# Moving the second norm, the load of y and the up pairs' combinations in a hybrid decoder layer

## The diff under test

It does five things. (1) In the first up pair ScalarE copies e1 out, makes the t6 halves and copies c12 out before the second norm's logarithms, and TensorE's third norm sum moves from between p3 and p4 to behind p7. (2) The load of y moves from between the first and the second set of keys to behind the fourth. (3) The combinations f1, d, f2 and f3 of every up pair run on VectorE, in line with its other work. (4) At the end TensorE sums the first group's squares after a quarter of the second group's last product. (5) At the end ScalarE takes square, logarithm and exponential of one group after the other, and VectorE's additions and multiplications alternate in halves of a group.

```diff
--- before.py
+++ after.py
@@ -247,7 +247,7 @@
                       first=["ga", "p5", "gb", "p1", "p3", "p4", "p7", "p2", "p6"])
         fu_act = Steps(sem("fu_act"), ["e5", "e1", "c12", "e4", "c21", "sqa", "sqb"])
         fu_dve = Steps(sem("fu_dve"), ["ga", "c11", "ra", "c22", "rb", "gb"])
-        fu_pool = Steps(sem("fu_pool"), ["f1", "d", "f2", "f3"])
+        fu_sum = Steps(sem("fu_sum"), ["f1", "d", "f2", "f3"])
         S_ORDER = ("s5", "s1", "s7", "s2", "s6")
         us_raw, us_hi, us_lo = sem("us_raw"), sem("us_hi"), sem("us_lo")
         ut_g, ut_raw, ut_sum, ut_hi, ut_lo = (sem(f"ut_{x}") for x in ("g", "raw", "sum", "hi", "lo"))
@@ -900,11 +900,11 @@
                     load_keys(pages, s)
                 if r == 0:
                     load_nc(1)
-                    sp.wait_ge(y_stored, 16 * (NC + 1))
-                    sp.dma_start(YT, y_dram[:, :, C:C + TT]).then_inc(y_in, 16)
                 if r == 1:
                     sp.wait_ge(tt_done, tt_upto[3 * HN - 1])
                     load_nc(2)
+            sp.wait_ge(y_stored, 16 * (NC + 1))
+            sp.dma_start(YT, y_dram[:, :, C:C + TT]).then_inc(y_in, 16)
             for r in range(HP):
                 pages = pages_of(r)
                 if r == 0:
@@ -1554,8 +1554,6 @@
                 product(n, "p1", SSUM["s1"], 2)
                 pe.wait_ge(fu_act.sem, fu_act.after(n, "e5"))
                 product(n, "p3", half(WUP[0], 0), 1, more=True)
-                if n == 0:
-                    pe_norm(pe, 1, (2,))
                 if n:
                     pe.wait_ge(w_split[1], V_FF0 + n + (PV_RW - V_BR0 + 1))
                     pe.wait_ge(fu_act.sem, fu_act.after(n - 1, "c21"))
@@ -1563,6 +1561,8 @@
                 s_wait(n, "s7")
                 pe.wait_ge(fu_act.sem, fu_act.after(n, "e1"))
                 product(n, "p7", SSUM["s7"], 2, more=True)
+                if n == 0:
+                    pe_norm(pe, 1, (2,))
                 s_wait(n, "s2")
                 pe.wait_ge(fu_act.sem, fu_act.after(n, "e4"))
                 product(n, "p2", SSUM["s2"], 3, more=True)
@@ -1607,9 +1607,10 @@
             pe.wait_ge(w_split[1], PAIRS - PV_FILL)
             pe.wait_ge(evac[1], PAIRS - 1 - PV_FILL)
             pe_end(0, 0, KT)
-            pe_end(1, 0, KT)
+            pe_end(1, 0, KT // 4)
             pe.wait_ge(evac[0], PAIRS - PV_FILL)
             pe_end_sum(0)
+            pe_end(1, KT // 4, KT)
             pe_end(2, 0, KT // 2)
             pe_end_sum(1)
             pe_end(2, KT // 2, KT)
@@ -1981,13 +1982,15 @@
                     t_high("t2", 2)
                     t_high("t2", 3)
                     s_high(0, "s6")
-                    act_rms(act, 1)
+                keep(n, "e1", e_keep[:, 1], 2, "p1")
+                if n == 0:
                     for k in range(KH):
                         t_high("t6", k)
-                keep(n, "e1", e_keep[:, 1], 2, "p1")
                 if n >= 2:
                     act.wait_ge(ra_st[n % 2], 16 * (n // 2))
                 keep(n, "c12", RA[n % 2][:, G:2 * G], 1, "p3")
+                if n == 0:
+                    act_rms(act, 1)
                 if more:
                     a1_high(n + 1)
                     s_high(n + 1, "s5")
@@ -2047,15 +2050,10 @@
                 part = rstd[:, g * G:(g + 1) * G]
                 act.activation(part, part, ACT.Exp, scale=-0.5).then_inc(rms_ready[2], 1)
 
-            end_square(0)
-            end_square(1)
-            end_log(0)
-            end_exp(0, 1)
-            end_log(1)
-            end_square(2)
-            end_exp(1, 3)
-            end_log(2)
-            end_exp(2, 5)
+            for g in range(NG):
+                end_square(g)
+                end_log(g)
+                end_exp(g, 2 * g + 1)
 
         @block.vector
         def _(dve):
@@ -2632,7 +2630,15 @@
                 raw = FSC[c % 2][1][k][:, 0:TS]
                 dve.tensor_tensor(raw, raw.bitcast(F32), FSC[c % 2][0][k][:, 0:TS], ALU.subtract).then_inc(ff_ready, 1)
 
+            def combine(n, name, dst, a, b, op, step=None):
+                if step is not None:
+                    dve.wait_ge(fu_act.sem, fu_act.after(n, step))
+                else:
+                    dve.wait_ge(fu_sum.sem, fu_sum.after(n, "d"))
+                fu_sum.done(dve.tensor_tensor(dst, a, b, op), name)
+
             dve.sem_inc(fu_dve.sem, 1)
+            dve.sem_inc(fu_sum.sem, 1)
             dve.wait_ge(unit_done, 2 * V_FF0)
             s_sum(0, "s7")
             s_sum(0, "s2")
@@ -2673,8 +2679,12 @@
                     s_sum(n + 1, "s6")
                 else:
                     a_low(N_UP, 0)
+                e5, e1, e4 = (e_keep[:, i] for i in range(3))
+                combine(n, "f1", e1, e1, RA[n % 2][:, G:2 * G], ALU.add, "c12")
+                combine(n, "d", e5, e4, e5, ALU.subtract, "e4")
+                combine(n, "f2", e1, e1, e5, ALU.add)
                 dve.wait_ge(fu_pe.sem, fu_pe.after(n, "p7"))
-                dve.wait_ge(fu_pool.sem, fu_pool.after(n, "d"))
+                dve.wait_ge(fu_sum.sem, fu_sum.after(n, "d"))
                 fu_dve.done(dve.tensor_tensor(RA[n % 2][:, 0:G], PS[:, 2, 0:G], e_keep[:, 0], ALU.add), "c11")
                 rectified(n, "ra", RA[n % 2], "c11")
                 if more:
@@ -2686,8 +2696,10 @@
                     dve.sem_inc(evac[0], N_UP)
                     for k in range(KT // 2):
                         ff_low(0, k)
+                dve.wait_ge(fu_sum.sem, fu_sum.after(n, "f2"))
+                combine(n, "f3", e1, e1, RB[n % 2][:, 0:G], ALU.subtract, "c21")
                 dve.wait_ge(fu_pe.sem, fu_pe.after(n, "p6"))
-                dve.wait_ge(fu_pool.sem, fu_pool.after(n, "f3"))
+                dve.wait_ge(fu_sum.sem, fu_sum.after(n, "f3"))
                 if n >= 2:
                     dve.wait_ge(rb_st[n % 2], 16 * (n // 2))
                 fu_dve.done(dve.tensor_tensor(RB[n % 2][:, G:2 * G], PS[:, 4, 0:G], e_keep[:, 1], ALU.add), "c22")
@@ -2738,11 +2750,12 @@
                                              norms[2][2][:, at], ALU.mult, ALU.mult).then_inc(out_made, 1)
 
             end_add(0)
+            end_normed(0, 2, range(KT // 2))
             end_add(1)
-            end_normed(0, 2, range(KT // 2))
+            end_normed(0, 2, range(KT // 2, KT))
+            end_normed(1, 4, range(KT // 2))
             end_add(2)
-            end_normed(0, 2, range(KT // 2, KT))
-            end_normed(1, 4, range(KT))
+            end_normed(1, 4, range(KT // 2, KT))
             end_normed(2, 6, range(KT))
 
         @block.gpsimd
@@ -2807,22 +2820,6 @@
             for k in range(3):
                 pool.wait_ge(evac[(KH + k) % 2], (KH + k) // 2 + (V_OUT0 - PV_FILL + 1))
                 pool.tensor_tensor(t7_raw[k], XT[:, KH + k, 0:G], XT[:, KH + k, G:2 * G], ALU.add).then_inc(ut_sum7, 1)
-
-            def combine(n, name, dst, a, b, op, step=None):
-                if step is not None:
-                    pool.wait_ge(fu_act.sem, fu_act.after(n, step))
-                else:
-                    pool.wait_ge(fu_pool.sem, fu_pool.after(n, "d"))
-                fu_pool.done(pool.tensor_tensor(dst, a, b, op), name)
-
-            pool.sem_inc(fu_pool.sem, 1)
-            for n in range(N_UP):
-                e5, e1, e4 = (e_keep[:, i] for i in range(3))
-                combine(n, "f1", e1, e1, RA[n % 2][:, G:2 * G], ALU.add, "c12")
-                combine(n, "d", e5, e4, e5, ALU.subtract, "e4")
-                combine(n, "f2", e1, e1, e5, ALU.add)
-                pool.wait_ge(fu_pool.sem, fu_pool.after(n, "f2"))
-                combine(n, "f3", e1, e1, RB[n % 2][:, 0:G], ALU.subtract, "c21")
 
 
 # ---- launch: one core; the host lays inputs and outputs out, and nothing else
```

## The program it belongs to

```python
merged = sigmoid(g_r) * (o_r @ w_br_rwkv) + sigmoid(g_f) * (o_f @ w_br_fox)
x = x + merged @ w_out
h2 = rms_norm(x, norm_ffn)                                  # the second norm
x = x + square(relu(h2 @ w_ffn_up)) @ w_ffn_down            # 1024 -> 4096 -> 1024
y = rms_norm(x, norm_final)                                 # the third norm
# o_r comes from the RWKV-7 recurrence, o_f from softmax attention over
# the prompt, and over paged keys and values (8 pages of 128) for each decode row
```

## Where the time went without the edit

| | |
|---|---|
| median of 3 runs | 2009.09 us (2006.95 to 2010.04) |
| the profiled execution | 2012.01 us, span 2009.9 us |
| TensorE (PE) busy | 1932.3 us, 96% of the span |
| VectorE (DVE) busy | 1146.3 us, 57% |
| ScalarE (ACT) busy | 707.2 us, 35% |
| GpSimd (POOL) busy | 272.1 us, 14% |

### Its profile

The page is one execution under the profiler, slowest core; times in us unless marked ns, Lnnn a source line. Parts: engine busy times, 40 slices in busy tenths (PEclk is TensorE's granted clock), DMA queues, the critical chain, the costliest instruction groups (busy, mean ns, idle before and its releaser), DMA issues.

```text
span 2009.9 us, 40418 instructions
## 1 busy us (share of the span) xinstructions
PE 1932.3 (96%) x16234; PEld 1789.5 (89%) x16234; DVE 1146.3 (57%) x1810; ACT 707.2 (35%) x1183; POOL 272.1 (14%) x244
## 2 busy tenths in 40 slices
PE   7999999999999998999899999999999999999997
PEld 7997579999999998975667999999999999999996
DVE  6556766656666665336877654867667543233334
ACT  5114433322333333144546533644344431111113
POOL 0000112222222221221110000112122100000000
PEclk9999999999999998999999999999999999999999
DMA  4212812222233325566464641042333352223212
GB/s 178 84 42 88 292 32 52 61 60 52 61 83 104 103 78 147 166 208 210 164 206 153 218 137 53 23 127 86 117 96 97 116 192 95 85 84 96 84 42 86
DMA packets 122218, 224.13 MB, mean 112 GB/s; under 512 B 64006, under 2 KB 67366, under 8 KB 120758
## 3 DMA queue, kind: packets, MB, share of 16 engines
q1 hardware_dynamic: 119766, 213.49, 33.9%
q10 hardware_dynamic: 2304, 8.50, 1.3%
HBM read 167.00 MB, written 54.96 MB: 110 GB/s over the span
## 4 chain that ended last, share of the span: by engine, by line
PE 69%; issue 14%; DVE 8%; DMA 2%; ACT 2%; SPq 2%; POOL 1%; DVEq 0%; ACTq 0%; POOLq 0%
PE ps L349 27%; PE ps L1517 10%; PE ps L1527 6%; PE ps L441 5%; PE ps L443 4%; PE ps L442 4%; PE ps L1138 2%; PE ps L1139 1%; PE ps L1169 1%; DMA normed<-in_kp 1%; SPq L892 1%; SPq L886 1%; DVE arena L2197 1%; DMA normed<-in_vp 1%; DVE arena L2190 1%
## 5 line engine op out<-in xcount | busy, mean ns | idle before, releaser
L349 PE MATMUL ps<-ff_tiles_a,wb_split 128*128 128x350 f32 (+1 forms) x1422 | 231.4, 323 | 0.6 <-DVE ff_tiles_a L2633 0.6
L349 PEld LDWEIGHTS ps<-ff_tiles_a,wb_split 128*128 128x128 f32 x1422 | 228.8, 189 | 1.2 <-DVE ff_tiles_a L2633 0.8
L2533 DVE TENSOR_TENSOR arena<-arena,ps 128x1050 f32<-128x1050 f32 x39 | 48.7, 1249 | 270.4 <-PE ps L349 270.3
L2760 POOL TENSOR_TENSOR arena<-arena,constants 64x512 f32<-64x512 f32 x100 | 121.7, 1217 | 332.3 <-DVE arena L2190 322.3
L1517 PE MATMUL ps<-t_halves,s_halves 128*128 128x350 f32 x960 | 162.6, 326 | 3.8 <-issue 3.4
L361 ACT CAST wb_split<-weights 128x1024 fp32r<-128x1024 f32 x56 | 58.5, 1045 | 302.4 <-PE ps L349 298.3
L1517 PEld LDWEIGHTS ps<-t_halves,s_halves 128*128 128x128 f32 x960 | 157.1, 190 | 4.9 <-issue 4.7
L443 PE MATMUL ps<-fill_high,w_fill_low 128*128 128x350 f32 x468 | 153.0, 327 | 0.0
L1138 PE MATMUL ps<-arena 64*64 64x64 f32 x1600 | 113.2, 220 | 10.6 <-DVE arena L2220 5.3
L1138 PEld LDWEIGHTS ps<-arena 64*64 64x64 f32 x1600 | 101.2, 134 | 24.6 <-issue 15.0
L349 PE MATMUL ps<-h_high,w_split 128*128 128x350 f32 (+1 forms) x576 | 114.0, 329 | 2.9 <-DVE w_split L365 2.9
(11 more groups left out here) (390 smaller groups left out, 4257.0 us busy)
## 6 DMA issues: line engine op xcount, KB each, us to landing
weights<-in_wu SPq DMA_DIRECT2D x122, 512.0 KB, 4.2
normed<-in_vp SPq DMA_DIRECT2D x64, 260.0 KB, 4.8
normed<-in_kp SPq DMA_DIRECT2D x64, 256.0 KB, 5.4
arena<-chunk_dram SPq DMA_DIRECT2D x10, 1248.0 KB, 6.9
ff_tiles_a<-ff_dram SPq DMA_DIRECT2D x20, 524.0 KB, 5.5
arena<-gate_dram SPq DMA_DIRECT2D x16, 525.0 KB, 4.2
ff_dram<-squares SPq DMA_DIRECT2D x16, 524.0 KB, 4.1
ff_dram<-arena SPq DMA_DIRECT2D x16, 524.0 KB, 3.5
```

What stands on the lines that cost most here:

```text
L349: last = pe.matmul(PS[:, 3 * s + g, 0:n], ws[s][wh][:, k * P:(k + 1) * P], tile_of(x[xh], k)[:, g * G:g * G + n], start=(k == 0 and wh + x ...
L2533: dve.tensor_tensor(dst, dst, grp(s), ALU.add).then_inc(evac[s], 1)
L2760: ch_pool.done(pool.tensor_tensor(Bm[lv % 2][part, :, 0:n], MB[part, :, 0, part], mask.unsqueeze(1).to_broadcast([n, NH, n]), ALU.mult), f ...
```

## A guess before measuring

The prediction took TensorE as the bound inside the sixteen up pairs. Its terms, +2.2 us for the first pair and +0.7 us for the tail, all else zero, sum to +2.9 us: 2011.8 us, range 2007.5 to 2015.5.

## Timing with the edit

The edit hardly moved the run time (+0.32%).

| | before | changed |
|---|---|---|
| median, 11 runs each | 2007.92 us | 2016.65 us |
| lowest and highest | 2005.76 to 2017.16 | 2011.30 to 2023.72 |
| ratio | 1 | 1.0032, 95% interval 1.0019 to 1.0046 |
| VectorE busy (profiled) | 1146.3 us | 1149.6 us |
| GpSimd busy (profiled) | 272.1 us | 205.0 us |

The change makes the kernel slower by 0.32%, about 6.4 us (3.8 to 9.2). The two medians alone lie 8.7 us (0.43%) apart, which is still inside that interval. Both kernels scatter by 11 us and more from run to run, so single spans can't be compared. The traces can, if the span is cut where the work is the same: at the first matmul of the first pair's ga, at the last matmul of the last pair's gb, and at the first matmul of the last product at the end.

The account below looks back on a forecast made before the run.

Parts of the forecast that it names:

- e4: First up pair: ScalarE's copy of product p4, which p2 needs; forecast to end near 1298.8, against 1297.77 before.
- First up pair, forecast +2.2 us: First up pair: TensorE's gap moves from p7 to p2, growing 1.0 us; slow weight loads there cost 1.2 us more.
- the main risk on the slower side: Longer gap leaves more products after p2 slow, and the tail's table loads overlap less with waits: 2015 us.
- The four combinations buy nothing in the other fifteen pairs, and I count them as zero: Up pairs after the first: moving the combinations from GpSimd to VectorE gains zero, as TensorE is the bound.
- The load of y counts zero: Moving y's load: zero, since each set of keys is still fetched only after the set before was used.
- Tail, forecast +0.7 us: Kernel's end: VectorE starts near 1989.5, not 1993.4, but later groups take about 6.7 us each; 2006.9 against 2006.2.

## Looking back

### Why the forecast fell short

The forecast was +2.9 us, within 0.2%; the measured change is +0.32% (0.19 to 0.46%). On the 2009.1 us that the forecast started from that is 2015.5 us, the upper end of its range (2007.5 to 2015.5), and the median of 2016.65 us lies above it. (The forecast's own sum gives 2012.0 us where it says 2011.8.) **The main cause is work that now stands behind something else at two places where TensorE needs it. In the first up pair the copy of product p4 (e4), which p2 needs, stands behind the norm's last logarithm, and that waits for a sum that has moved behind p7: 2.1 us over the up pairs. In the last pair three combinations stand in VectorE's queue behind a wait for the next stage's weights: 1.9 us where the down projection starts. The tail adds 0.4 us.** The whole change without the move of y gave 5.0 us for the same three stretches, so these are sizes to about half a microsecond, each from one trace of a kernel. The timed runs point the same way: with the last pair's combinations ahead of the wait the ratio was 1.0012 (0.9999 to 1.0025) and with the first pair in its old order 1.0020 (1.0007 to 1.0033), against 1.0032, but these intervals overlap. The other 2 us of the measured 6.4 lie within its interval, and no trace ties them to the change (see 5).

1. *First up pair, forecast +2.2 us: right in mechanism, off in size.* The forecast said that the third logarithm, now behind the products p4 and p7, holds back e4 and so p2 by 1.0 us, and that the slow start behind a gap then costs p2 another 1.2. The first pair (from the first weight load of its first product, ga, to that of the next pair's) grew from 28.6 to 31.4 us, by 2.8. Counted from the first load, p2 starts 0.9 us later. The clock behind the gap is the term that was mis-sized: p2 and p6 need 5.82 us for their 24 loads where the kernel before took 3.94 for the same 24, so the slow start cost 1.9 us and not 1.2. The other two traces of the same first pair had 5.77 and 6.16 us. The forecast had named this as the main risk on the slower side. The other fifteen pairs shrank by 0.7 us, which the forecast did not have (the second pair's wait of 0.4 us for ScalarE is gone), so that the up pairs as a whole came to +2.1. With only the third norm sum put back between p3 and p4, they took 347.0 us instead of 349.2, against 347.1 before: its new place behind p7 is what cost, as forecast.

2. *"The four combinations buy nothing in the other fifteen pairs, and I count them as zero": the step that failed.* The combinations are the sums and differences (f1, d, f2, f3) that went from GpSimd to VectorE. TensorE indeed never waited for them inside the pairs: with the first pair in its old order and all combinations on VectorE the other fifteen pairs took 318.5 us, as before. But zero was read from the waits of the pairs alone, and the last pair hands over to the down projection. There VectorE's queue has a wait of 12.5 us for the weights of the next stage, and f1, d and f2 stand behind it. GpSimd had made them during that wait. In the trace the four cost TensorE 1.3 us ahead of the first down product and 0.6 us more ahead of the second. With f1, d and f2 placed ahead of that wait, still on VectorE, 1.4 of the 1.9 us came back.

3. *The load of y counts zero: right.* With the load moved alone, the kernel took 0.9995 of the time (0.9983 to 1.0006); with the move taken out of the change, 1.0029 was left of 1.0032. The reason given, that each set of keys is fetched only after the one before has been used, no run tested; the waits on keys were 6.6 us before and 7.4 with the move alone.

4. *Tail, forecast +0.7 us: right in mechanism, off in size.* No run took the tail's part alone; this is read from the two traces. The forecast had VectorE start its multiplications earlier, but wait for a ScalarE chain in each later group. VectorE starts 3.9 us earlier and pays for it with a whole ScalarE chain per group, 6.7 us from one group's first multiplication to the next (2000.80, 2007.52 and, with 0.3 us of waiting for TensorE, 2014.56), as forecast. Its last multiplication is 1.1 us later by the start of the last product, but the end only 0.4 us: the stores behind it needed 3.0 us instead of 3.7 (twelve of their issues spread over 17.1 us instead of 12.1). Of the 4.2 us of a group's ScalarE chain 2.6 are two table loads of 1.28 us. Where nothing else is waited for, the next operation starts 0.01 or 0.02 us after its load in both kernels. The Trainium skill, ScalarE: Activation LUTs, section "What ACT_TABLE_LOAD costs", gives 1283 ns for the load and about 1380 ns of drain, 2.66 us for a switch. The load agrees with the trace (1.28 us); the drain does not show: in the changed kernel's first pair the load (at 1300.81) starts 0.02 us after the logarithm ends, and the exponential starts 0.01 us after the load. By that page's figure an estimate of the group's period would be 6.7 + 2 x 1.38 = 9.5 us; the measured 6.7 decides.

5. *The scatter.* One span says little here: the time before the up pairs differs by up to 11 us between traces, mostly with the granted clock (0.99 up to 1265 us in the four traces where the up pairs start at 1269.2 to 1274.4 us, 0.98 in the four where they start at 1273.7 to 1280.6). The half-clock stretch of 20 us in the changed kernel's profile showed in two of the five experiments with y's load moved as well, in the other three for a few microseconds or not at all, and in neither of the two traces with y's load in its old place, of which one had a few microseconds. That is too few to tell by traces, and the timed runs show no cost of the move. The other 2 us may be the clock. At the same mean granted clock the changed kernel, with and without the move of y, lay 4.3 us above the kernel before at 0.989 (7 runs against 8) and 2.8 us at 0.987 (7 against 5), no more than what the stretches add up to. And 12 of 47 runs of the kernels with the combinations on VectorE had a mean clock of 0.986 or less, against 5 of 47 with them on GpSimd, though a longer slow start by itself lowers the mean a little. That suggests that the change makes such runs more frequent, and does not settle it.

### What to carry to other kernels

When work moves from an idle engine to one that is off the path, look at what stands ahead of it in the new queue, above all at the last turn of a loop, where the queue already holds the wait of the next stage; placing it before that wait gave back 1.4 of 1.9 us here. When a copy that one product needs is moved ahead of a long chain, see which later copy now stands behind the chain: the gap only moves, and the forecast must also follow the clock behind it. Where runs scatter more than the effect, cut the trace at points of equal work and compare the stretches.

### What the hardware showed that was not expected

VectorE's own operations became faster when GpSimd fell silent. In the up pairs (1320 to 1600 us), groups by form, before and changed: count, busy us, mean ns.

```profile
L2580 DVE TENSOR_TENSOR s_halves<-arena,s_halves 128x512 fp32r<-128x512 f32 x68 | 54.0, 826 | 0.0
```
```profile
L2578 DVE TENSOR_TENSOR s_halves<-arena,s_halves 128x512 fp32r<-128x512 f32 x65 | 42.3, 684 | 0.0
```

The same operation, with two inputs from SBUF, took 826 ns beside GpSimd's combinations and 684 ns without them. The other traces agree: 846 ns with the combinations on GpSimd, 684 to 686 in the five with them on VectorE. Not every operation is slowed: the low half of the weights (128x1024, two inputs from SBUF as well) took 1225 ns in both kernels. So 67 us of work taken from GpSimd added only 3.3 us to VectorE's busy time, where the four combinations of sixteen pairs at 0.52 us each are 33 us. The Trainium skill, GPSIMD Engine Reference, section "1. Specifications", says that GpSimd's SBUF interfaces are shared with VectorE and contend with its instructions of two SBUF inputs; on this operation the traces agree, with 142 ns of 826.

The clock behind a gap is not the same each time. Behind the same 3.4 us gap ahead of p7 the granted clock was 0.54 over the next 3.6 us in the kernel before and 1.00 over the next 3 us with the first pair's old order. Windows of the two:

```profile
1294.40:1298.00 3.60, 3.60 (x13) 3.24 (x13) 3.60 (x6) 2.73 (x5) 1.08 (x2) 0.54 0.00 0
```
```profile
1296.00:1299.00 3.00, 2.17 (x12) 1.92 (x12) 3.00 (x7) 2.90 (x6) 0.00 (x0) 1.00 0.00 0
```

The Trainium skill, TensorE: Matmul & The Clock Gate, section "Part 1: The HAM clock gate", says that the count of matmuls at the low clock varies between runs of one kernel. These two traces, of two kernels with the same gap, fit that, with 1.2 us lost in the one and none in the other. In the unchanged kernel the time goes with the clock over whole runs: of 35 runs of it beside the experiments, the eight at a mean granted clock of 0.990 took 2006.8 to 2010.4 us, and the four at 0.983 to 0.985 took 2014.6 to 2021.2 us.
